# A decoder layer: compression inputs kept by parity, values projected like keys, and local and query projections in own float32

### What is the reference?

```python
h = rms_norm(x, mix_pre_g)
proj = h @ w_in                    # 1024 x 2072
u_pool, u_conv, q, kv, gate_logits = split(proj, offsets)
k_c, v_c, k_s, v_s, k_w, v_w = [a.reshape(B, S, 2, 64) for a in split(kv, 6)]

def compress(kv, pos, w1, w2):     # 63 blocks of 32 tokens, one every 16
    blocks = kv[:, idx] + pos[None, None, :, None, :]
    return gelu(flat(blocks) @ w1) @ w2

# pooling (windows 2..16) and a causal convolution of 31 taps read the block's
# own 128 tokens and a halo; layer norm, silu and a product follow the convolution.
# Attention of 128 queries x 8 heads: compressed, selected and window branches.
x = x + rms_norm(concat(y_pool, y_conv, y_nsa) @ w_out, mix_post_g)
# then cross-attention into 256 memory tokens, then the squared-ReLU MLP (4096)
```

### What was edited?

- The local steps `a`, `g`, `p` and the query multiply the raw weights with `x_sum`, the sum of the high and low part of the inputs, in own float32: 160 columns a local step, where three products over 256 columns ran, and one product for the query where three ran. Their ten pieces are no longer split.
- The compression inputs are written by VectorE straight from PSUM, even and odd tokens on different halves of the partitions, with the norm's scale. The position term is no longer added to each block; its product with the weights is one more column of the same products, and enters as the bias of the gelu.
- The values of both kinds become `t_step`s with the weights stationary, over 1024 and 640 tokens; VectorE scales them, and TensorE transposes them tile by tile.
- `x_sum` is made earlier. The value pieces are loaded ahead of the bias tables, and the bias tables ahead of the first compression weights. Convolution taps, layer norm, square root, silu and gelu change their places in the lists.

```diff
-T_STEPS = [("kc", 0), ("vc", 0), ("a", 0), ("g", 0), ("a", 1), ("g", 1), ("p", 0), ("p", 1), ("ks", 0), ("kw", 0)]
+T_STEPS = [("kc", 0), ("vc", 0), ("a", 0), ("g", 0), ("a", 1), ("g", 1), ("p", 0), ("p", 1), ("ks", 0), ("kw", 0),
+           ("vs", 0), ("vw", 0)]
+STEP_N = {"a": LOC, "g": LOC, "p": LOC, "kw": WIN, "vw": WIN}
...
+         + T_STEPS[0:1] + X[3:] + T_STEPS[1:2] + XN + T_STEPS[2:8] + many("q", 4))
+MIDDLE = T_STEPS[8:10] + many("v", 2) + CK[:4] + many("cv", 4)
...
-UNSPLIT = ("ck", "cv")
+UNSPLIT = ("ck", "cv", "a", "g", "p", "q")
...
+        def step_out(j):
+
+            n = STEP_N.get(T_STEPS[j][0], SEQ)
+            if n == LOC:
+                c0 = LOC * ((j - 2) % 3)
+                return [ps[:, 4 + (j - 2) // 3, c0:c0 + LOC]]
+            return [ps[:, 2 * (j % 2) + c, 0:n // 2] for c in range(2)]
...
+        def value_tiles(b):
+
+            t0, n = ((0, 4), (4, 4), (NT, 4), (NT + 4, 1))[b]
+            return v_st[:, t0:t0 + n, :, :].rearrange("p t g c -> p (t g) c"), ps[:, b, 0:n * P].rearrange("p (t c) -> p t c", c=HD)
...
-                if piece == ("v", 0):
+                if piece == ("ck", 0):
...
+            wait_split(pool, ("x", 7))
+            local = slice(SEQ - LOC, SEQ)
+            pool.tensor_tensor(x_sum[:, :, :], xh[:, :, local].bitcast(F32), xl[:, :, local].bitcast(F32), ALU.add).then_inc(x_summed, 1)
...
+                    pe.wait_ge(t_ev, {8: 1, 9: 2, 10: 9, 11: 10}[j])
+                if step[0] in ("vs", "vw"):
+                    cs = slice(0, P) if step[0] == "vs" else slice(P, 2 * P)
+                    weights = [[x.rearrange("p (k n) -> p k n", k=4)[:, k % 4, cs] for x in split_of(("v", k // 4))] for k in range(KC)]
+                else:
+                    piece_ready(step)
+                    weights = [[chunked(x)[:, k, :] for x in split_of(step)] for k in range(KC)]
                 for k in range(KC):
+                    hi, lo = weights[k]
                     if j == 0:
                         piece_ready(("x", k))
-                    for c in range(parts):
-                        w = n // parts
-                        ts = slice(SEQ - n + c * w, SEQ - n + (c + 1) * w)
-                        last = three_pass(ps[:, bank + c, 0:w], hi[:, k, :], lo[:, k, :], xh[:, k, ts], xl[:, k, ts],
-                                          k == 0, k == KC - 1)
+                    if step[0] == "vs" and k % 4 == 0:
+                        piece_ready(("v", k // 4))
+                    for c, out in enumerate(step_out(j)):
+                        ts = slice(SEQ - n + c * (n // 2), SEQ - n + (c + 1) * (n // 2))
+                        last = three_pass(out, hi, lo, xh[:, k, ts], xl[:, k, ts], k == 0, k == KC - 1)
+                if step[0] == "vs":
+                    last.then_inc(v_mm, 1)
+                else:
+                    last.then_inc(used, 2 if step[0] == "vw" else 1)
...
+            def local_step(j):
+
+                piece = T_STEPS[j]
+                pe.wait_ge(raw_in[RAW[piece][0]], 16 * RAW_USE[piece])
+                w = chunked(raw_of(piece))
+                for k in range(KC):
+                    last = nc.tensor.matmul(step_out(j)[0], w[:, k, :], x_sum[:, k, :], start=k == 0, stop=k == KC - 1)
...
+            for j in range(2, 5):
+                local_step(j)
             pe.wait_ge(diag_done[1], 1)
-            pe.wait_ge(km_ev, 8)
             for c in range(2):
                 last = nc.tensor.matmul(ps[:, 6 + c, :], ones[:, :], diag_x[:, 4 * c:4 * c + 4, :], start=True, stop=True)
             last.then_inc(bc_mm[1], 1)
-            for j in range(2, 6):
-                t_step(j)
+            for j in range(5, 8):
+                local_step(j)
+
+            pe.wait_ge(bc_ev[1], 1)
+            for i in range(4):
+                pe.wait_ge(raw_in[RAW["q", i][0]], 16 * RAW_USE["q", i])
+                for e in range(2):
+                    k, cs = 2 * i + e, slice(e * HALF, (e + 1) * HALF)
+                    last = nc.tensor.matmul(ps[:, 6, :], x_sum[:, k, HALO:LOC], raw_of(("q", i))[:, cs], start=k == 0, stop=k == KC - 1)
+                last.then_inc(used, 1)
             pe.wait_ge(rel_in, 16)
             pe.wait_ge(rel_ready, 2)
-            pe.wait_ge(t_ev, 4)
-            pe.wait_ge(bc_ev[1], 1)
+            pe.wait_ge(t_ev, 8)
...
-            for i in range(4):
-                piece_ready(("q", i))
-                hi, lo = split_of(("q", i))
-                for e in range(2):
-                    k, cs = 2 * i + e, slice(e * HALF, (e + 1) * HALF)
-                    last = three_pass(ps[:, 4, :], xh[:, k, own], xl[:, k, own], hi[:, cs], lo[:, cs], k == 0, k == KC - 1)
-                last.then_inc(used, 1)
+                nc.tensor.matmul(ps[:, TABLE_BANK[b], 0:ds.stop - ds.start], rel_rep[:, :, :], onehot[:, ds], start=True, stop=True)\
+                    .then_inc(table_mm, 1)
             t_step(8)
...
+                w, half, c0 = chunked(raw_of(piece)), i % 2, (2 * CPAD + 2) * (i // 2)
                 for j in range(8):
-                    last = nc.tensor.matmul(ps[:, 4 + kv, 126 * (i // 2):126 * (i // 2) + 126], w[:, j, :],
-                                            cm[kv][:, 8 * (i % 2) + j, :, :], start=i % 2 == 0 and j == 0, stop=i % 2 == 1 and j == 7)
+                    last = nc.tensor.matmul(ps[:, 4 + kv, c0:c0 + 2 * CPAD + 1], w[:, j, :], cm[kv][:, j, half:half + 2 * CPAD + 1],
+                                            start=half == 0 and j == 0, stop=half == 1 and j == 7)
...
+            t_step(10)
+            t_step(11)
+
+            def values_transposed(b):
+
+                src, t0, n = ((vs_t, 0, 4), (vs_t, 4, 4), (vw_t, 0, 4), (vw_t, 4, 1))[b]
+                for t in range(n):
+                    last = nc.tensor.transpose(ps[:, b, t * P:(t + 1) * P], src[:, (t0 + t) * P:(t0 + t + 1) * P], ident[:, :])
+                last.then_inc(v_tr, 1)
+
+            pe.wait_ge(cm_pos, 4)
             compress_hidden(0, 0)
-
-            piece_ready(("v", 0))
-            piece_ready(("v", 1))
-            pe.wait_ge(t_ev, len(T_STEPS))
-            wv = [[x.rearrange("p (k n) -> p k n", k=4) for x in split_of(("v", i))] for i in range(2)]
-            for t in range(NT):
-                ts = slice(t * P, (t + 1) * P)
-                if t == 3:
-                    pe.wait_ge(cv["ca"], 1)
-                    channel_mean(ca, ps[:, 7, 0:P], cv["mean"])
-                if t == 6:
-                    pe.wait_ge(cv["sq"], 2)
-                    channel_mean(ch[:, :, 0:P], ps[:, 7, P:2 * P], cv["var"])
-                if t >= 4:
-                    pe.wait_ge(v_lo, t - 3)
-                for k in range(KC):
-                    hi, lo = wv[k // 4]
-                    last = three_pass(ps[:, t % 4, 0:2 * P], xh[:, k, ts], xl[:, k, ts], hi[:, k % 4, :], lo[:, k % 4, :], k == 0, k == KC - 1)
-                if t < NT - 1:
-                    last.then_inc(v_mm, 1)
-                else:
-                    last.then_inc(used, 2)
-                if 4 <= t < NT - 1:
-                    compress_hidden(0, t - 3)
+            pe.wait_ge(t_ev, 11)
+            values_transposed(0)
+            values_transposed(1)
+            compress_hidden(0, 1)
+            pe.wait_ge(t_ev, 12)
+            values_transposed(2)
+            values_transposed(3)
+            pe.wait_ge(cv["ca"], 1)
+            channel_mean(ca, ps[:, 7, 0:P], cv["mean"])
+            compress_hidden(0, 2)
+            compress_hidden(0, 3)
+            pe.wait_ge(cv["sq"], 2)
...
+            for b in range(4):
+                act.wait_ge(v_tr, b + 1)
+                tiles, heads = value_tiles(b)
+                A(tiles[:, :, 0:HD], heads, ACT.Copy).then_inc(v_hi, 1)
+            for c in range(2):
+                act.wait_ge(cv["dev"], c + 1)
+                A(ch[:, c, 0:P], ca[:, c, :], ACT.Square).then_inc(cv["sq"], 1)
+            act.wait_ge(cv["var"], 1)
+            A(sd[:, :], ps[:, 7, P:2 * P], ACT.Sqrt, bias=smc("eps")).then_inc(cv["sd"], 1)
+            for c in range(2):
+                act.wait_ge(cv["z"], c + 1)
+                A(ca[:, c, :], ca[:, c, :], ACT.Silu, bias=smc("ln_b", c), scale=smc("ln_g", c)).then_inc(cv["silu"], 1)
+            gelu(0)
...
             def block_inputs(kv):
+                dve.wait_ge(used, USE_NO[T_STEPS[kv]])
+                if kv == 0:
+                    dve.wait_ge(bc_ev[1], 1)
                 for g in range(NKV):
-                    for half in range(2):
-                        V.tensor_tensor(*block_input(kv, g, 1 - g, half), ALU.add).then_inc(cm_d[kv], 1)
+                    rows = slice(HD * g, HD * g + HD)
+                    src, rx = (x.rearrange("p (c j e) -> p e j c", e=2, j=8) for x in (pair(kv)[rows, :], rx_bc[rows, :]))
+                    for par in range(2):
+                        last = V.tensor_tensor(cm[kv][HD * par:HD * par + HD, :, CPAD * g:CPAD * g + CPAD],
```

(124 more changed lines are left out.)

78 lines of the change are left out of this document (29 added, 49 removed).

### Where does the old version spend its time?

One profiled execution on the slowest core, in us unless ns is written; L12 is line 12 of the kernel. 1 busy time (PEld: TensorE's weight loads), 2 busy tenths in 40 slices (PEclk: granted clock), 3 DMA queues, 4 the chain that ended last, 5 costly groups with the idle time before them and its releaser, 6 DMA issues.

```text
span 401.8 us, 5163 instructions; the slowest of 8 cores (398.2 to 401.8 us)
## 1 busy us (share of the span) xinstructions
PE 349.2 (87%) x1901; PEld 295.7 (74%) x1901; DVE 292.1 (73%) x458; ACT 247.7 (62%) x345; POOL 79.8 (20%) x87
## 2 busy tenths in 40 slices
PE   0899986849995999979879998999799889799984
PEld 0899875848895999867748786888588667677763
DVE  1679316999999923568879787548796877779872
ACT  4677655603073136587778658548787877867951
POOL 1000006942017000536672301000020000000000
PEclk9999998959997999999998999999999999999996
DMA  6999999226924012430558899985989999999941
GB/s 191 323 339 319 324 299 322 94 85 149 156 90 157 0 54 64 148 106 1 157 158 228 257 253 266 288 262 146 281 204 240 344 302 313 322 333 343 330 158 52
DMA packets 25993, 84.93 MB, mean 211 GB/s; under 512 B 4167, under 2 KB 5591, under 8 KB 25968
## 3 DMA queue, kind: packets, MB, share of 16 engines
q1 hardware_dynamic: 24928, 81.45, 67.4%
q0 software_dynamic: 1040, 3.15, 3.6%
HBM read 84.12 MB, written 0.76 MB: 211 GB/s over the span
## 4 chain that ended last, share of the span: by engine, by line
PE 43%; issue 29%; DVE 9%; ACT 6%; DMA 5%; POOL 4%; SPq 3%; DVEq 0%; POOLq 0%; ACTq 0%
PE ps L348 11%; PE ps L349 10%; PE ps L350 10%; DVE w_l L1258 3%; DMA raw<-in_in_v 2%; DMA raw<-in_wk 2%; PE ps L625 2%; DVE cm_k L1384 2%; PE ps L691 2%; DMA cmp<-table 1%; PE ps L703 1%; POOL p_win L501 1%; PE ps L704 1%; POOL rsum L495 1%; ACT ks_h L1025 1%
## 5 line engine op out<-in xcount | busy, mean ns | idle before, releaser
L1258 DVE TENSOR_TENSOR w_l<-raw,w_h 128x1024 fp32r<-128x1024 f32 x78 | 97.4, 1273 | 27.4 <-ACT w_h L973 26.7
L973 ACT ACTIVATE w_h<-raw 128x1024 fp32r<-128x1024 f32 x80 | 83.1, 1057 | 32.4 <-PE ps L350 18.0
L1256 DVE SCALAR_TENSOR_TENSOR w_l<-raw,sm,w_h 128x1024 fp32r<-128x1024 f32 x40 | 49.8, 1282 | 11.8 <-ACT w_h L971 11.6
L971 ACT ACTIVATE w_h<-raw,sm 128x1024 fp32r<-128x1024 f32 x40 | 45.3, 1150 | 14.1 <-DMA raw<-in_w 9.7
L348 PE MATMUL ps<-xh,w_h 128*128 128x512 f32 (+2 forms) x112 | 39.7, 354 | 6.9 <-DVE ch L1331 6.9
L349 PE MATMUL ps<-xl,w_h 128*128 128x512 f32 (+2 forms) x112 | 38.5, 344 | 0.0
L350 PE MATMUL ps<-xh,w_l 128*128 128x512 f32 (+2 forms) x112 | 38.5, 344 | 0.0
L348 PE MATMUL ps<-w_h,aT_h 128*128 128x512 f32 x76 | 30.9, 407 | 1.8 <-DVE w_l L1256 1.8
L348 PE MATMUL ps<-w_h,hidT_h 128*128 128x512 f32 x64 | 26.2, 409 | 7.0 <-DVE w_l L1258 3.6
L522 POOL TENSOR_TENSOR rsb<-ssb,half_neg 128x1 f32<-128x1 f32 x3 | 1.7, 563 | 153.0 <-DVE ssb L1551 153.0
L348 PEld LDWEIGHTS ps<-xh,w_h 128*128 128x128 f32 x112 | 22.8, 204 | 9.7 <-DVE ch L1331 7.3
(11 more groups left out here) (270 smaller groups left out, 860.3 us busy)
## 6 DMA issues: line engine op xcount, KB each, us to landing
raw<-in_w SPq DMA_DIRECT2D x64, 512.0 KB, 11.8
raw<-in_in_t SPq DMA_DIRECT2D x10, 512.0 KB, 7.6
raw<-in_wk SPq DMA_DIRECT2D x8, 512.0 KB, 7.5
raw<-in_xT SPq DMA_DIRECT2D x8, 512.0 KB, 7.0
raw<-in_xn SPq DMA_DIRECT2D x8, 512.0 KB, 7.7
raw<-in_wout SPq DMA_DIRECT2D x8, 512.0 KB, 4.7
raw<-in_wv SPq DMA_DIRECT2D x8, 512.0 KB, 6.8
raw<-in_wq SPq DMA_DIRECT2D x8, 512.0 KB, 7.3
```

The costliest lines, as they stand in the source:

```text
L971: A(w_h[s][:, :], src, ACT.Copy, scale=smc(gain, k)).then_inc(hi_done, 1)
L973: A(w_h[s][:, :], src, ACT.Copy).then_inc(hi_done, 1)
L1256: V.scalar_tensor_tensor(low, src, smc(gain, k), high.bitcast(F32), ALU.mult, ALU.subtract).then_inc(lo_done, 1)
L1258: V.tensor_tensor(low, src, high.bitcast(F32), ALU.subtract).then_inc(lo_done, 1)
```

### How fast was the old version?

| | |
|---|---|
| measured time | 411.48 us (411.47 to 411.49) |
| the profiled execution | 403.57 us, span 401.8 us on the slowest core, 398.2 to 401.8 over the cores |
| TensorE, its weight loads | 349.2 us (87%), 295.7 us (74%) |
| VectorE, ScalarE, GpSimd | 292.1 us (73%), 247.7 us (62%), 79.8 us (20%) |
| mean granted TensorE clock | 0.958 on that core |
| DMA | 84.93 MB, mean 211 GB/s |

### Did it help?

Change in run time: -5.1%.

The kernel after takes 382.16 us (380.71 to 383.81). Its ratio to the kernel before, executions of both run side by side, is 0.9492, with a 95% interval of 0.9456 to 0.9528: 5.1% faster. The two executions of before on which the forecast was built took 411.5 us, and eight later ones took 401.8 to 409.8. The ratios in this document leave out executions in which some cores ran at a lower clock and the time was some per cent longer, so 0.9492 stands for about 402.6 to 382.2 us, 20.4 us. On the scale of the 411.48 us it stands for 390.6 us.

The account below looks back on a forecast made before the run. A relay between engines before attention was the bound: keys near 83 us instead of 100, values 5, idle 5, against 4 to 5 us for the chain and 2 for clock or loads; net 18 to 19, so 392.5 us, range 385 to 402.

Parts of the forecast that it names:

- The relay in front of attention: Between early loads and attention: a relay, not one engine, holds the kernel; what the start gains the end should gain.
- The price of own float32: TensorE's local and query products: about 2.3 us a local step over 160 columns, query about 7 us against 5.5.
- The compression inputs: On VectorE, ahead of attention: made once from PSUM, they should fall from 11.6 us plus two evictions to about 8.
- The values: TensorE's value stage before attention: weights as stationary side give some 5 us, and the idle before them 5 more.
- the shorter stream: Value matmuls on TensorE: 10.9 and 7 us plus 2 us of transposes against some 24 us, giving some 5 us.
- the idle stretch ahead of it: TensorE's idle time just before the value stage: its removal gives 5 us.
- the value weights' place behind the tables: Load order before the value stage: value weights, landed at 113.3 us, no longer stand behind the table transfers.
- A lower clock: Loss set against the gains on the way to attention: a lower clock or late loads may take 2 us more.
- The exposed chain: Before the first exponential: square root, silu, gelu and exp, formerly hidden in the value loop, cost 4 to 5 us.
- The sum: Whole kernel: net gain of 18 to 19 us after the losses for the chain, clock and late loads.
- its terms of 17, 5 and 5 us: Gains before attention: keys start near 83 us instead of 100, values some 5 us, idle before them 5 more.

### Why was the prediction right, and where a step was not?

**The main cause.** TensorE no longer waits for VectorE's list on the way to attention. In the trace of before it stood three times for it, 4.3, 6.9 and 4.6 us, 15.8 us in all, and in the trace after 2.5 us; the first exponential moved from 161.8 to 140.8 us, and all behind it took 240.0 us before and 240.2 after. With local and query projections put back in three passes, their pieces split again, the kernel gave 6.2 of the 20.4 us back (0.9647 of before, against 0.9492 for the whole change). With the values put back by token it gave 10.7 us back (0.9757). By subtraction some 3.5 us are left for the compression inputs and the load order, but that is an estimate: parts of a relay need not add up, as the compression inputs show below.

**The relay in front of attention** was forecast as the bound, and all work behind as a mere shift. That held. The keys were to start near 83 us instead of 100: they started at 82.9 us.

**The price of own float32** was forecast at 2.3 us a local step and 7 us for the query. Three local steps took 6.5 us, 2.2 each, and the query 7.0. For it ScalarE lost ten high parts and VectorE ten low parts, and the local steps no longer needed the norm's diagonal: the wait of 4.3 us for it is gone, and came back with 3.4 us when the three passes were put back.

**The compression inputs** were forecast at 8 us of VectorE and took 8.1. But by themselves they are worth almost nothing: with this part alone in the kernel before, it took 401.97 us, 0.9976 of before (0.9941 to 1.001). The keys started 5 us earlier. Part of that was lost at the wait ahead of the values, which grew from 4.6 to 6.7 us, because the value weights were requested behind the bias tables and landed at 110.4 us. Another 1.7 us were lost in front of the first exponential, which came 5.1 us behind the start of the last value product instead of 3.4: the gelu's bias is now copied out of PSUM first, and the 1.28 us load of the gelu's table waits for that copy. The load order alone gave nothing either (0.999). Both together were timed only where half of the cores ran at a low clock; on the other four, at 0.96, the spans are 393.3 against 396.9 us, 0.991, and the stretch from the gates to the first exponential, which the new compression inputs alone had lengthened from 44.4 to 47.2 us, is back at 44.2. So the two do help each other, by an estimated 2 us (3.6 together, about 1 and 0.4 us alone).

**The values: the step whose mechanism failed.** The forecast gave 5 us to the shorter stream and 5 to the idle stretch ahead of it, and put that idle down in part to the value weights' place behind the tables. The sum of the two terms was near the 10.7 us measured. The mechanism wasn't. Their place alone, moved in the kernel before, changed nothing. What counts is the order of the sums. With the weights stationary, the contraction is the outer loop: half of the products for the selected values need only the first value piece, and TensorE did 24 of them from 103.3 to 108.8 us, while VectorE still made the second low part (ready at 111.0). By token each tile needs both pieces. With this early start alone withheld, and every product as in the kernel after, it took 388.3 us, 0.9658 of before: 6.7 us, more than half of the values' part, the lower clock behind the longer wait included. The early start needs the first piece in time: it was requested at 80.3 us here and at 105.5 us in the kernel before, so it may well depend on the load order, though by itself that order gave nothing. The kernel after with the old load order was not run.

The shorter stream is the smaller term. By token it is 8 tiles of 24 products of 256 columns, which start 0.120 us apart in the trace before: 23.0 us. By channel it is 48 products of 512 columns, 0.228 us apart, and 48 of 320 columns, 0.147 us apart, 18.0 us in all, since window values are no longer computed for three tiles that no window reads. That is 5.0 us less, and the 13 transposes cost 1.4: 3.6 us, not 5. The forecast's own figures, 24 less 10.9, 7 and 2, gave 4.1.

**A lower clock** was booked as a loss of up to 2 us with late loads. No such loss is seen: the mean granted clock on core 7 rose from 0.958 to 0.974, a gain of a size that no run isolates. In the kernel before the clock stood at 0.50, the level of 1.2 GHz, from 85 to 91.5 us and from 126.5 to 130 us, right behind the waits of 6.9 and 4.6 us. In the kernel after, core 7 waited 2.2 us at 108.8 us and then ran at 0.67 from 110 to 115 us; core 3, whose longest wait for VectorE was 1.2 us, kept 1.00.

**The exposed chain** was forecast at 4 to 5 us. Square root, silu, gelu and exp now stand between the last mean and the first exponential, which takes 5.9 us where the loop's end took 3.2: it costs 2.7 us. The step was right in kind and too large, because the loop by token had its own end, a gelu and a row maximum, to pay. The trace shows each table load at 1.28 us, and gelu and exp begin 0.01 to 0.02 us behind theirs. The Trainium skill, ScalarE: Activation LUTs, section "What ACT_TABLE_LOAD costs", gives about 1283 ns for the load, with which this trace agrees, and a further 1380 ns to drain, which these loads don't show.

**The sum.** 18 to 19 us were forecast and 20.4 measured, on core 7 of the two traces 21.0 to the first exponential. The forecast had TensorE at attention 25 us earlier (its terms of 17, 5 and 5 us add up to 27), and the traces show 23.7, of which 16.9 ahead of the keys. Against that the chain was 2 us too dear, and the 2 us for clock and loads did not come. So terms that were too generous and terms that were too dear cancelled in part, and the closeness of the sum is in part luck.

A first explanation of ours fell on the way. With values by token TensorE waited 5.7 us for VectorE's last convolution taps, and we took that, with the lowered clock behind it, for most of the 10.7 us. With the convolution's mean moved to a later tile, the wait moved to the evictions of the values. With the taps spread over the tiles besides, no such wait was left, and the stretch from the gates to the first exponential was 47.7 instead of 51.7 us, still 10 us longer than in the kernel after, with no gain in the spans (0.977 of before, against 0.9757). The longest wait in a view need not be the main cost.

### What carries over to other kernels?

When an engine waits for operands that come in pieces, let the loop over pieces be the outer one, so that the first piece can be worked off over everything while the next is made; this was worth 6.7 us here for no change in the products. A cheaper step on a relay between engines shows its worth only when the next link is free too: compression inputs 3.5 us cheaper let the keys start 5 us earlier, and alone gained 1 us, which is within the noise. Test a suspected wait by taking it away and looking at when the next stage starts and at the time of the whole, not at the wait. And where a table of ScalarE is loaded in front of a function, look at what stands just ahead of the load: a small copy there kept 1.28 us of loading from being hidden.

### What did the runs show of the hardware?

- VectorE's instructions with two inputs in SBUF stretched while GpSimd worked there: in the kernel before, the key inputs (64x504) took 1.94 us each with GpSimd busy for 4.7 of 5 us, and the same instructions for values 1.03 us with it idle. Fourteen convolution taps behind 110.9 us took 6.4 us in the kernel after, with GpSimd making low parts for over half of that time, and 24 taps with it idle took the same 6.4 us in the kernel with values by token. The Trainium skill, SBUF — State Buffer, section "SBUF: two separate sides", calls the pair of ports that the two engines share "an exclusive lock"; both stretches fit that.
- Own float32 over 160 columns started every 0.27 us a product (6.52 us for 24), while a three-pass product over 256 columns took 3 x 0.12 us: for these steps the unsplit form costs TensorE less than the three passes did, and saves the split besides. Over 512 columns it is the other way round, 7.0 us for the query's eight products against 5.5 us for three passes. Three passes over 160 columns were not run.
